# Latent attention in pairs of heads: separate signals for two heads' scores, and another order of VectorE's and ScalarE's small work

## What was changed

Scores of the two heads carry an event each (`pair.scores{m}.0`, `.1`), and VectorE waits for them one by one. For the latent pairs, TensorE begins the scores of head 0 after the previous pair's minimum of head 0, and those of head 1 after its minimum of head 1. On ScalarE the copies of a latent pair stand ahead of the exponentials of the same slot. On VectorE the latent pairs' low part moves one slot later, behind that slot's minima, and the sum that ends the rotation of queries is its own function, behind the minima of its slot.

```diff
-                if m:
+                if g >= 4:
+                    pe.wait_ge(*at(f"pair.biased{m - 1}.0"))
+                elif m:
                     pe.wait_ge(*at(f"pair.biased{m - 1}.1"))
...
                         q, k = qM[rows, 2 * (g - 4) + e, i * P:n], kM[rows, 2 * (g - 4) + e, 0:n]
+                        if e:
+                            pe.wait_ge(*at(f"pair.biased{m - 1}.1"))
                     last = mm(bank[2 + e][:, 0:n], q, k, start=True, stop=g >= 4)
+                    if g >= 4:
+                        last.then_inc(*tick("pair_pe", f"pair.scores{m}.{e}"))
                 if g < 4:
                     for e in range(2):
-                        last = mm(bank[2 + e][:, i * P:n], identR, maskR, start=False, stop=True)
-                last.then_inc(*tick("pair_pe", f"pair.scores{m}"))
+                        mm(bank[2 + e][:, i * P:n], identR, maskR, start=False, stop=True)\
+                            .then_inc(*tick("pair_pe", f"pair.scores{m}.{e}"))
...
+                for m in pairs_at(t, 7):
+                    if m >= 16:
+                        pair_copy(m)
                 for m in pairs_at(t, 1):
                     pair_exp(m)
...
                 for m in pairs_at(t, 7):
-                    pair_copy(m)
+                    if m < 16:
+                        pair_copy(m)
...
-                dve.wait_ge(*at(f"pair.scores{m}"))
                 for e in range(2):
+                    dve.wait_ge(*at(f"pair.scores{m}.{e}"))
...
-                chain(stt(ss[:], turned, s, rope[:, 1, :], ALU.mult, ALU.mult), "rope_dve", f"rope.sin{g}")
+                stt(ss[:], turned, s, rope[:, 1, :], ALU.mult, ALU.mult).then_inc(*tick("rope_dve", f"rope.sin{g}"))
+
+            def rotated(g):
+
+                dve.wait_ge(*at(f"rope.sin{g}"))
                 tt(sq[:, g, :], sq[:, g, :], ss[:], ALU.add).then_inc(*tick("rope_dve", f"rope.rotated{g}"))
...
                 for g in pair_ends(t, 11):
-                    pair_low(g)
+                    if g < 4:
+                        pair_low(g)
...
                 for m in pairs_at(t, 0):
                     pair_biased(m)
+                if t in (166, 178):
+                    rotated((t - 166) // 12)
+                for g in pair_ends(t, 12):
+                    if g >= 4:
+                        pair_low(g)
```

## What the kernel has to compute

```python
def _mla_attention(q_nope, q_rope, k_nope, k_rope, v):
    seq = q_nope.shape[1]
    scale = (MLA_NOPE_DIM + MLA_ROPE_DIM) ** -0.5

    def block(i):
        ...
        logits = (jnp.einsum('bqhd,bkhd->bhqk', qn, k_nope)
                  + jnp.einsum('bqhr,bkr->bhqk', qr, k_rope)).astype(jnp.float32) * scale
        logits = jnp.where(mask, logits, NEG_INF)
        p = jax.nn.softmax(logits, axis=-1).astype(v.dtype)
        return jnp.einsum('bhqk,bkhd->bqhd', p, v)

    return _merge_blocks(lax.map(block, jnp.arange(seq // Q_BLOCK)))

def _even_mixer(h, w_in, b_forget, q_norm, w_uq, kv_norm, w_ukv, w_out, cos, sin):
    ...
    mla_out = _mla_attention(q_nope, q_rope, k_nope, k_rope, v)
    return jnp.concatenate([fox_out, mla_out], axis=-1) @ w_out
```

## Where the time went without the edit

| | us |
|---|---|
| time, median of 3 runs (2019.5 to 2020.75) | 2019.94 |
| the profiled execution's own time | 2019.7 |
| its span in the trace | 2017.7 |
| TensorE busy | 1993.0 (99%) |
| VectorE busy | 1148.4 (57%) |
| ScalarE busy | 821.7 (41%) |
| DMA queue of the weights, share of 16 engines | 23.5% |

### Profiler output for the unedited kernel

One profiled execution on the slowest core, in us unless ns is written; L12 is line 12 of the kernel. 1 busy time (PEld: TensorE's weight loads), 2 busy tenths in 40 slices (PEclk: granted clock), 3 DMA queues, 4 the chain that ended last, 5 costly groups with the idle time before them and its releaser, 6 DMA issues.

```text
span 2017.7 us, 30031 instructions
## 1 busy us (share of the span) xinstructions
PE 1993.0 (99%) x11917; PEld 1608.7 (80%) x11917; DVE 1148.4 (57%) x1896; ACT 821.7 (41%) x1293; POOL 3.8 (0%) x6
## 2 busy tenths in 40 slices
PE   9999999999999999999999999999999999999998
PEld 6776698888888887788888888777777678888888
DVE  6455467633556766657643555877666565424532
ACT  5447454333334454454323333643443432212222
POOL 0000000000000000000000000000000000000000
PEclk9999999999999999999999999999999999999999
DMA  5112023223223211122222324111111122323221
GB/s 192 63 53 84 22 84 105 91 89 112 87 82 123 69 63 63 63 84 84 99 93 100 104 73 145 42 45 42 64 43 43 43 84 105 104 84 104 86 102 63
DMA packets 26992, 165.58 MB, mean 82 GB/s; under 512 B 3200, under 2 KB 3328, under 8 KB 11008
## 3 DMA queue, kind: packets, MB, share of 16 engines
q1 hardware_dynamic: 25872, 161.69, 23.5%
q10 hardware_dynamic: 1008, 2.30, 0.4%
HBM read 160.83 MB, written 2.10 MB: 81 GB/s over the span
## 4 chain that ended last, share of the span: by engine, by line
PE 88%; DVE 6%; ACT 3%; issue 1%; DMA 0%; SPq 0%; DVEq 0%; ACTq 0%
PE bank L474 25%; PE bank L476 24%; PE bank L475 24%; PE bank L1127 2%; PE bank L745 1%; ACT hH L1324 1%; DVE hL L2092 1%; PE bank L951 1%; PE bank L772 1%; PE bank L975 1%; DVE x L2088 1%; ACT wH L1324 1%; PE bank L761 1%; PE bank L1216 1%; PE bank L1214 1%
## 5 line engine op out<-in xcount | busy, mean ns | idle before, releaser
L474 PE MATMUL bank<-hH,wH 128*128 128x512 f32 x1368 | 552.2, 404 | 2.7 <-DVE hL L2054 2.6
L476 PE MATMUL bank<-hH,wL 128*128 128x512 f32 x1368 | 533.6, 390 | 0.0
L475 PE MATMUL bank<-hL,wH 128*128 128x512 f32 x1368 | 533.0, 390 | 0.0
L1324 ACT ACTIVATE wH<-raw 128x2048 fp32r<-128x2048 f32 (+3 forms) x199 | 294.2, 1488 | 116.1 <-PE bank L476 105.1
L474 PEld LDWEIGHTS bank<-hH,wH 128*128 128x128 f32 x1368 | 257.6, 188 | 69.3 <-issue 14.8
L476 PEld LDWEIGHTS bank<-hH,wL 128*128 128x128 f32 x1368 | 257.4, 188 | 54.5
L475 PEld LDWEIGHTS bank<-hL,wH 128*128 128x128 f32 x1368 | 257.9, 189 | 46.1
L2003 DVE TENSOR_TENSOR wL<-raw,wH 128x2048 fp32r<-128x2048 f32 x96 | 219.7, 2289 | 125.6 <-ACT wH L1324 125.6
L474 PE MATMUL bank<-mH,wH 128*128 128x512 f32 (+1 forms) x610 | 233.1, 382 | 0.0
L476 PE MATMUL bank<-mH,wL 128*128 128x512 f32 (+1 forms) x610 | 232.9, 382 | 0.0
L475 PE MATMUL bank<-mL,wH 128*128 128x512 f32 (+1 forms) x610 | 232.9, 382 | 0.0
(11 more groups left out here) (346 smaller groups left out, 2789.4 us busy)
## 6 DMA issues: line engine op xcount, KB each, us to landing
raw<-in_ffn_up SPq DMA_DIRECT2D x44, 1024.0 KB, 4.9
raw<-in_mlp_up SPq DMA_DIRECT2D x16, 1024.0 KB, 4.9
raw<-in_mlp_down SPq DMA_DIRECT2D x16, 1024.0 KB, 4.9
raw<-in_ffn_down SPq DMA_DIRECT2D x16, 768.0 KB, 4.3
raw<-in_odd_in SPq DMA_DIRECT2D x12, 1024.0 KB, 4.9
raw<-in_dn_qkv SPq DMA_DIRECT2D x12, 1024.0 KB, 4.9
raw<-in_ffn_down SPq DMA_DIRECT2D x16, 640.0 KB, 3.9
raw<-in_even_in SPq DMA_DIRECT2D x7, 1024.0 KB, 4.9
```

Of the source, the lines that this page charges most:

```text
L474: mm(out, a, c, start=first, stop=False, skip_group_check=joined)
L475: mm(out, a, d, start=False, stop=False, skip_group_check=joined)
L476: return mm(out, b, c, start=False, stop=last, skip_group_check=joined)
L1324: return nc.scalar.activation(out, in_, func, **kw)
```

## Measured

Change in run time: -0.35%.

| | before | after |
|---|---|---|
| time, median of 8 runs, us | 2020.56 (2019.07 to 2020.84) | 2013.26 (2011.97 to 2015.62) |
| ratio of after to before, 95% interval | | 0.9965 [0.9957, 0.9974] |
| span of the profiled execution, us | 2017.7 | 2010.4 |
| TensorE busy, us | 1993.0 | 1991.0 |
| start of the first latent scores, us | 175.09 | 174.72 |

The gain is made in the latent pairs. From the start of their first scores to the start of their last value product is called the latent stretch here: 66.82 us before (241.91 - 175.09), 59.63 us after (234.35 - 174.72), 7.19 us less. From there on the trace is only shifted: the last value product starts 7.56 us earlier, and the span ends 7.3 us earlier.

The account below looks back on a forecast made before the run. TensorE was taken to bound the kernel, busy 1993.0 of 2017.7 us. Savings of 4.0 - 0.8 us for minima, 0.9 for copies and 0.7 for transposes, 4.8 us in all, gave 2015.1 us, range 2013.5 to 2018.0.

Parts of the forecast that it names:

- the turn-taking of scores and minima: Latent pairs: TensorE scores both heads in 2.00 us, then waits 0.60 us for the second head's minimum before the next scores.
- the minimum that came 1.37 us late behind the low part: VectorE, narrow pair: scores end at 206.33 us, the minimum starts at 207.70 because the low part sits ahead of it.
- the term for minima: TensorE's latent scores: of 4.0 us in nine waits for VectorE's minimum, all but 0.8 us would go.
- copies ahead of exponentials, 0.9 us: ScalarE, latent pairs: doing copies first would shorten the value product's 1.1 us wait for them, saving 0.9 us.
- transposes, 0.7 us: TensorE before the last pair: the new order would save 0.7 of the 1.0 us that transposes wait for scaled probabilities.
- delays nothing soon needed: VectorE, latent pairs: the low part, moved behind the narrow pair's minimum, would hold up nothing needed soon; no size given.
- The rival: Copies make ScalarE wait for transposes, delaying later minima 0.6 us for half of 16 pairs: 2024.7 us; slower, chance 0.06.

## Looking back

### Why the kernel became faster, and why the prediction fell short

**Main cause.** TensorE no longer waits between the scores of one latent pair and those of the next. Before, nine such waits cost 4.0 us of idle time, and after none is left. Each of them also cost about 0.3 us more that the profile counts as busy, 2.4 us in all, so that these waits account for 6.4 us. The time from the first latent scores to the last value product fell from 66.82 to 59.63 us, 7.19 us, and the kernel's time from 2020.56 to 2013.26 us, ratio 0.9965 [0.9957, 0.9974].

**Two parts carry it, and both are needed.** The separate signals alone brought 4.25 us of these 7.19 us (time 2017.04 us), the new order alone 4.33 us (2015.92 us). The signals remove the two stalls in each group of four pairs that come from scores and minima taking turns. The order removes the one ahead of the wide pair (512 keys), which the signals only shorten, and either of them removes the single stall behind the rotation of the queries. In the order it is the low part of the value product that counts: with it alone put back, the time was 2017.53 us and those 59.63 us became 63.21. The minimum of the narrow pair (128 keys) then stood behind the low part on VectorE, the low part waited for ScalarE's high part, and TensorE stalled for 1.33 us ahead of the next wide pair. The sum that ends the rotation and the copies to SBUF, each put back alone, left 59.80 us and 59.46 us (times 2013.41 and 2012.82 us): neither brings anything beside the other two parts.

**What the prediction had right.** It placed the effect: TensorE bounds the latent pairs, no arithmetic goes, most of the gain is idle time of TensorE, and what follows is merely shifted. It named both mechanisms that count, the turn-taking of scores and minima and the minimum that came 1.37 us late behind the low part. In its turn-taking it counted the minimum of the second head, 0.60 us, behind 2.00 us of scores; the first head's minimum, 0.69 us from 210.39 us on, also ran behind both heads' scores.

**The step that failed first: the term for minima.** It took the 4.0 us of waits for minima, subtracted 0.8 for what would stay, and counted 3.2 us. Nothing stayed, and the waits were not the whole price. In one group the idle time was 0.58 + 0.39 + 0.35 = 1.32 us, yet the group went from 14.00 to 11.79 us, 2.21 us. The scores behind the waits took 2.00, 1.57 and 1.13 us, and 1.72, 1.29 and 0.87 us without, 0.82 us in all that stood in the busy time. Both kernels run the same 300 matmuls in the same order from the first latent scores to the last value product. Compared one by one, the nine matmuls that stood behind waits for minima account for 6.4 of the 7.19 us, 4.0 idle and 2.4 busy, twice the term. The rest is small: about 0.3 us in transposes near 191 us, 0.2 in value products right behind the scores, and 0.2 at the last wait for probabilities.

**The second: copies ahead of exponentials, 0.9 us.** ScalarE's copies of transposed probabilities to SBUF were put ahead of its exponentials, and that was to shorten the value product's wait for them. It brought nothing on balance. The value product waited 1.10 us for copies before and 1.09 us after. On ScalarE two copies of weights, 1.99 us from 196.46 us on, stand ahead of the copies wherever the exponentials are. With the new order alone that wait was gone; with the signals too the value product came earlier and met the same copies. With the signals alone it grew to 1.7 us. The order without the copies' move was not run by itself, so what their place is worth without the separate signals stays open. The wait for copies is one part of the 1.4 us by which the two halves (4.25 and 4.33 us) add up to more than the whole. In idle time, 0.5 us come from this wait (1.1 gained by the order, 0.6 lost by the signals), 0.7 from the stall behind the rotation that either half removes, and 0.4 from the two waits ahead of wide pairs that the signals shorten from 0.58 to 0.36 us and the order removes; a wait of transposes that the signals alone add takes 0.2 off.

**The third: transposes, 0.7 us.** TensorE's transposes waited 1.04 us for the last pairs' scaled probabilities, and 0.89 us after the change. The change moved the low part behind the narrow pair's minimum, and by the prediction it "delays nothing soon needed" there. That was true of the minima but not of the division: the last but one pair's division now stands behind the low part, and the low part behind a high part that copies and exponentials delay. With the copies put back behind the exponentials this wait vanished, and the one for copies grew by 0.5 us. The division came 0.31 us earlier then, and TensorE, held up by the copies, reached this point 0.66 us later.

**The rival** in the prediction was that copies ahead would delay exponentials and so the next minima, with the time at 2024.7 us. The mechanism exists in another form: it is the high part that comes late, and minima are hurt only if the low part stands ahead of them. TensorE waited 1.33 us ahead of a wide pair with the low part alone put back, and 0.36 us with the copies and the rotation's sum put back as well. With the low part behind, copies cost and bring nothing on balance.

**The range** began at 2013.5 us and missed the median by 0.2 us. Its lower end lies near what the whole sum of idle times would give (2019.94 - 6.1 = 2013.84 us), as if that were the most that could be gained.

### What to carry to other kernels

In this kernel a wait on the engine that bounds cost about 0.27 us more than the idle time beside it: compare the same instructions with and without a wait, or the period of the loop with its pure work, before summing waits. Where two engines take turns over a pair of tiles, a signal for each tile let them overlap here, except where other work stood ahead in the waiting engine's order; look there for work whose own input comes late. Of a change with several orderings, test each alone: here two of the four parts brought nothing beside the other two, and two halves that gave 4.25 and 4.33 us gave 7.19 together.

### What the runs showed of the hardware

The price of a restart was steadier than expected. Scores of 512, 384 and 256 keys behind a wait took 0.28, 0.28 and 0.26 us longer than in a stream, at a granted clock of 1.00, so here it hardly depended on their length. It sits in the first of the four matmuls: with 512 keys this one ended 0.70 us after its start behind a wait, and in a stream 0.43 us after the end of the matmul ahead of it. The stall of 1.33 us, with the low part put back, lengthened its group by 1.59 us, that is by 0.26 us beyond its idle time, and behind the stall of 0.36 us, with the signals alone, the scores took 1.99 us where they took 1.72 in a stream, 0.27 us more. So here a short stall cost almost twice its idle time, and a long one little more than it.
